# Three adaLN tiles go from early to late pairs of the first feed-forward block, on top of earlier w2 rows and a new order

## The chip, the cores and the metric

One core of one Trainium2 chip runs the program. The metric is device time in microseconds (us). The profile names five engines: TensorE (PE, with its weight loads as PEld), VectorE (DVE), ScalarE (ACT), GpSimd (POOL) and SyncE (SP). All data come by DMA; SP issues most of the loads, POOL those of the adaLN matrix.

## What is computed

Two layers of an encoder over 256 tokens of width 1024, in float32. Each layer is a half-weighted SwiGLU block, a mixer, and another such block, and every sub-layer takes a shift, a scale and a gate from the condition vector:

```
cond = jax.nn.silu(c)
for layer in range(DEPTH):
    mod = (cond @ ada_w[layer] + ada_b[layer]).reshape(B_, N_MOD, D)
    sh1, sc1, g1, sh2, sc2, g2, sh3, sc3, g3 = [mod[:, i] for i in range(N_MOD)]
    h = modulate(rmsnorm(x, norm_g[layer, 0]), sh1, sc1)
    x = x + 0.5 * g1[:, None, :] * swiglu(h, ff_w13[layer, 0], ff_w2[layer, 0])
    ...
```

Here swiglu(h, w13, w2) is (silu(a) * b) @ w2, with a and b the two halves of h @ w13. Every nine-part `mod` is a matrix-vector product with a matrix of 1024 x 9216.

## The kernel before

**Numbers in two parts.** Each matmul operand is split into a high and a low part. ACT makes the high part (`split_hi`, L765; `w2_high`, L861; `u_high`, L857) and DVE subtracts to get the low one (`split_lo`, L1193; `w2_low`, L1199; `u_low`, L1215). PE then does three products: high by high, high by low, low by high.

**The first feed-forward block (FFN 0).** The hidden width 2816 is cut into eleven pairs of 128-wide rows, 0 to 10. In pair p, PE multiplies with two pieces of w13 of 1 MB (`w13(0, p, 0)` and `w13(0, p, 1)`, L1796). Between the two it transposes the hidden product u of pair p - 1 (`u_transpose`, L1958). Behind them it multiplies two rows of w2 of 512 KB each, rows 2p - 2 and 2p - 1 (`w2`, L1993 to L1998). So PE needs in turn from DVE: `u_mul(p - 1)` (L1209) for the transpose, then `u_low(p - 1)` for the first w2 row. Pairs 0 to 2 are worked out ahead, in four quarters of the input columns (`first_pairs`), while x is normed. The last pair, 10, is done one half of the tokens at a time. Its first transpose, that of pair 9, comes after only half of a piece.

**adaLN tiles.** A 1024-long part of `mod` is a sum over eight tiles of 128 x 1024. DVE multiplies a tile by one column of cond and adds it to a sum (`ada_tile`, L1256; the first tile of a sum is a plain product, L1253, or adds to a prepared sum, L1251). FFN 0 has 40 tiles, numbered 0 to 39 here: five sums g2 to g6. `ADA_COUNT[0]` says how many belong to each of the pairs 3 to 9. Within a pair, DVE does the first two behind `u_mul`, the next two behind `w2_low(2p - 1)`, and the rest at the end. Sums g2, g4 and g6 stand in the buffer `acc`, g3 and g5 in `xn`. One pair after a sum is complete, PE adds up its partitions, in one half behind the transpose of u and one behind the second piece of w13. g2 is a gate row (L2015, L2016), and ACT copies each of its halves out (`gate_copy`, L798). The others are columns, and DVE reduces them (L1316, L1320). The first tile of g4 overwrites `acc`, so it waits on `gate_ps` until PE has read both halves of g2.

**The ring of tiles.** The tiles lie in four buffers. POOL issues the load of tile n + 4 once DVE has used tile n (L658).

**Loads by SP.** SP issues loads in program order, and waits for a free buffer at each. Rows of w2 have four buffers, so row q waits until PE has used row q - 4. The pieces of w13 have seven.

Of the kernel before, what the change touches and what calls it, by code (L numbers as in the profile page):

```python
# [42 lines left out]
ACT = mybir.ActivationFunctionType  # L43
# [10 lines left out]
LAST = PAIRS - 1  # L54
VECTORS = (0, 1, 2, 3, 4, 6, 7, 5, 8, 9, 10, 15, 16, 11, 13, 12, 14, 17)
ADA_FIRST = [2, 8, 13, 17]
ADA_COUNT = [{3: 5, 4: 5, 5: 6, 6: 6, 7: 6, 8: 6, 9: 6}, {p: 5 for p in range(2, 10)},
             {p: 4 for p in range(2, 10)}, {2: 4, 3: 4}]

ACC_IN_XN = (1, 3, 5, 9, 11, 13, 15)  # L60
# [218 lines left out]
def build_program(nc, x_in, c_col, ada_w, ada_bT, norm_gT, ff_w13, ff_w2, w_in, w_out, a_qk_norm,  # L279
# [3 lines left out]
    with ctx:  # L283
# [29 lines left out]
        bias = arena[:, 0:4096].rearrange("p (t h r c) -> p t h r c", t=TT, h=B_HEADS, r=ROWS)  # L313
# [80 lines left out]
        def turned_pair(q, kk):  # L394

            return x_turned[:, 2 * q + kk, :]
# [117 lines left out]
        def _(sp):  # L514
# [82 lines left out]
                load_w2(0, q)  # L597
            for f in range(4):
                for p in range(PAIRS):
                    if (f, p) == (0, 1):  # L600
                        load_w2(0, 4)
                        load_w2(0, 5)
                    load_until(2 * (FFN_PAIR[f] + p) + 1)
                    if (f, p) == (0, 5):
                        sp.wait_ge(hlo_done, HLO[0] + 16)
# [9 lines left out]
                    if (f, p) == (1, 0):  # L615
                        sp.wait_ge(tp_fill, tp_head(3))
                    if 2 * p + 2 < NC:
                        if f or p > 1:
                            load_w2(f, 2 * p + 2)
                            load_w2(f, 2 * p + 3)  # L620
                    elif f < 3:
                        load_w2(f + 1, 0)
                        load_w2(f + 1, 1)
# [135 lines left out]
        def _(act):  # L759
# [202 lines left out]
            def first_high(q):  # L962
# [3 lines left out]
                for kk in range(2):  # L966
                    j = 2 * q + kk
                    nc.scalar.activation(hT_hi[:, j, :], turned_pair(q, kk), ACT.Identity, bias=modc[:, 0, j:j + 1],
                                         scale=acol[:, 0, j:j + 1]).then_inc(hhi_done, 2)
            def first_modulated(q):  # L970

                for kk in range(2):
                    j = 2 * q + kk
                    nc.scalar.activation(x_mod[:, j, :], turned_pair(q, kk), ACT.Identity, bias=modc[:, 0, j:j + 1],
                                         scale=acol[:, 0, j:j + 1]).then_inc(first_mod, 1)

            norm_squares(0, 0)
            norm_squares(0, 1)
# [3 lines left out]
                                     ps[:, TURN_BANK[q], :], ACT.Copy).then_inc(x_copied, 1)  # L982
            for q in range(QUARTERS):
                unit_high(q, 0)
                unit_high(q, 1)
                first_high(q)
                unit_high(q, 2)
                if q > 1:
                    first_modulated(q)
            w2_high(0)  # L990
            w2_high(1)
            silu(0, 0)
# [190 lines left out]
        def _(dve):  # L1183
# [224 lines left out]
            def ffn(f):  # L1408

                Q0, n0 = NC * f, 2 * FFN_PAIR[f]  # L1410
                for p in range(0 if f else FIRST, LAST):
# [9 lines left out]
                    split_lo(n0 + 2 * p + (2 if p else 3))  # L1421
                    if p:
                        w2_low(Q0 + 2 * p - 1)
                    for tile in tiles[2:4]:
                        ada_tile(*tile)
                    if p:
                        u_low(f, p - 1)
                    if g is not None:
                        mod_half(g, 0, spare_bank(f, p) + 1)
# [100 lines left out]
            for q in range(QUARTERS):  # L1530
                first_columns(q)
                if q == 0:
                    first_modulated(q)
                unit_low(q, 0)
                if q == 0:
                    first_low(q)
                unit_low(q, 1)
                if q == 1:
                    first_modulated(q)
                if q:  # L1540
                    first_low(q)
                if q < QUARTERS - 1:
                    for j in summed_tiles(q + 1):
                        first_tile(q + 1, j)
                unit_low(q, 2)
# [234 lines left out]
        def _(pe):  # L1780
# [99 lines left out]
            def first_pairs():  # L1880
# [7 lines left out]
                for q in range(QUARTERS - 1):  # L1888
                    for i in range(FIRST):
                        unit_high_part(q, i)  # L1890
                    for i in range(FIRST):
                        unit_low_part(q, i)
                    unit_second(q, 0)
                    pe.wait_ge(mod_red, q + 1)
                    first_rows(q + 1, PE_TILES[q + 1])
                    unit_second(q, 1)
                    first_sum(q + 1)
                    unit_second(q, 2)
                for i in range(FIRST):
                    unit_high_part(QUARTERS - 1, i)  # L1900
# [545 lines left out]
```

## Time and profile before

| | |
|---|---|
| median of 3 runs | 935.15 us (934.95 to 935.85) |
| the profiled execution, and its span | 934.99 us, 932.9 us |
| PE busy | 922.3 us of the span |
| DVE busy | 709.7 us |
| ACT busy | 460.8 us |
| HBM read | 237.48 MB |
| granted TensorE clock | 1.00 |

PE is busy in nearly all of the span, so what it does not do at once is seen as a few gaps between matmuls. The profile names the engine that ended each gap. A row of the timeline gives the start, the length, the engine, the line, and the number of instructions that were merged. In brackets stands the idle time before it and what ended it. Successive instructions of an engine overlap by some 0.1 us, so the step from one start to the next is a better price than the length.

### The profile page before, as it was taken

The page shows a single profiled execution, that of the slowest core. Times are in us where ns is not written, and L with a number is a line of the kernel's source. Part 1 is how long each engine was busy: PE and PEld are TensorE (multiplying, and loading weights), DVE is VectorE, ACT ScalarE, POOL GpSimd, SP SyncE. Part 2 cuts the span into 40 slices and gives each one's busy share as a digit, 9 for nine tenths or more (in the row PEclk, how much of TensorE's full clock was granted, in tenths as well). Part 3 has the DMA queues.
Part 4 walks back from the last instruction along what each step waited for, and adds up shares of the span by engine and source line. Part 5 has one row for each costly group of instructions (what it writes and reads, how often), then busy time and mean ns, then how long its engine had stood idle before and what let it go on. Part 6 is the DMA issues. An engine that isn't in the chain of part 4 may idle for free.

```text
span 932.9 us, 11280 instructions
## 1 busy us (share of the span) xinstructions
PE 922.3 (99%) x4381; PEld 760.7 (82%) x4381; DVE 709.7 (76%) x715; ACT 460.8 (49%) x643; POOL 111.4 (12%) x177
## 2 busy tenths in 40 slices
PE   9999999999999999999999999999999999999998
PEld 7778788888878888888888888888888888888886
DVE  5886999986979868798887779788767888553544
ACT  4374543445767757343443474452564572443421
POOL 1010112101531100111111001111100110000000
PEclk9999999999999999999999999999999999999999
DMA  9999989977644668999999459986776498565221
GB/s 318 348 376 369 387 295 332 367 249 212 241 146 169 226 204 282 332 317 347 336 310 340 145 185 322 322 286 220 261 255 219 152 339 281 181 199 163 89 91 46
DMA packets 151765, 239.27 MB, mean 256 GB/s; under 512 B 14752, under 2 KB 114848, under 8 KB 151584
## 3 DMA queue, kind: packets, MB, share of 16 engines
q1 hardware_dynamic: 132272, 169.17, 54.6%
q0 software_dynamic: 18864, 69.21, 20.5%
q8 instruction: 35, 0.57, 0.3%
q10 hardware_dynamic: 576, 0.17, 0.1%
q14 instruction: 18, 0.15, 0.0%
HBM read 237.48 MB, written 1.05 MB: 256 GB/s over the span
## 4 chain that ended last, share of the span: by engine, by line
PE 65%; DVE 2%; ACT 1%; issue 1%; POOL 0%; DVEq 0%; POOLq 0%; ACTq 0%
PE ps L1796 42%; PE ps L1993 6%; PE ps L1994 6%; PE ps L1998 6%; PE ps L1958 2%; PE ps L2255 1%; PE ps L1788 1%; PE ps L2008 0%; DVE acc L1256 0%; DVE xn L1343 0%; PE ps L2122 0%; DVE x L1347 0%; PE ps L1915 0%; PE ps L1914 0%; PE ps L1924 0%
## 5 line engine op out<-in xcount | busy, mean ns | idle before, releaser
L1796 PE MATMUL ps<-hi,hT_hi 128*128 128x512 f32 (+1 forms) x788 | 310.7, 394 | 0.8 <-DVE hT_hi L1391 0.8
L1796 PE MATMUL ps<-hi,hT_lo 128*128 128x512 f32 (+1 forms) x788 | 306.0, 388 | 0.0
L1796 PE MATMUL ps<-lo,hT_hi 128*128 128x512 f32 (+1 forms) x772 | 299.2, 388 | 0.0
L1796 PEld LDWEIGHTS ps<-hi,hT_hi 128*128 128x128 f32 x788 | 148.1, 188 | 31.2 <-issue 2.6
L1796 PEld LDWEIGHTS ps<-hi,hT_lo 128*128 128x128 f32 x788 | 148.0, 188 | 30.9 <-DVE hT_lo L1394 0.2
L1193 DVE TENSOR_TENSOR lo<-raw,hi 128x2048 fp32r<-128x2048 f32 (+1 forms) x69 | 155.3, 2256 | 22.3 <-ACT hi L765 22.2
L1796 PEld LDWEIGHTS ps<-lo,hT_hi 128*128 128x128 f32 x772 | 145.2, 188 | 28.7 <-issue 0.2
L765 ACT ACTIVATE hi<-raw 128x2048 fp32r<-128x2048 f32 (+1 forms) x69 | 130.4, 1891 | 9.3 <-DMA raw<-in_ff_w 5.1
L658 POOL DMA_DIRECT2D ada<-in_ada_w x128 | 69.1, 540 | 470.1 <-DVE acc L1256 177.4
L1256 DVE SCALAR_TENSOR_TENSOR acc<-ada,cond,acc 128x1024 f32<-128x1024 f32 x70 | 89.7, 1282 | 9.0 <-DMA ada<-in_ada_w 4.9
L1193 DVE TENSOR_TENSOR lo<-arena,hi 128x2048 fp32r<-128x2048 f32 x29 | 66.4, 2288 | 13.9 <-ACT hi L765 13.9
L857 ACT ACTIVATE u_hi<-ps 128x512 fp32r<-128x512 f32 x20 | 12.0, 600 | 128.9 <-PE ps L1958 128.9
L857 ACT ACTIVATE arena_r<-ps 128x512 fp32r<-128x512 f32 x20 | 12.0, 599 | 113.3 <-PE ps L1958 113.3
L1993 PE MATMUL ps<-arena_r 128*128 128x512 f32 x160 | 63.4, 396 | 0.0
L1993 PE MATMUL ps<-hi,u_hi 128*128 128x512 f32 x160 | 63.2, 395 | 0.0
L1994 PE MATMUL ps<-lo,arena_r 128*128 128x512 f32 x160 | 62.3, 390 | 0.0
L1994 PE MATMUL ps<-lo,u_hi 128*128 128x512 f32 x160 | 62.3, 390 | 0.0
L1199 DVE TENSOR_TENSOR lo<-raw,arena_r 128x1024 fp32r<-128x1024 f32 x44 | 53.6, 1220 | 10.4 <-ACT arena_r L861 10.4
L765 ACT ACTIVATE hi<-arena 128x2048 fp32r<-128x2048 f32 x29 | 55.4, 1910 | 1.3 <-PE ps L1796 1.3
L1199 DVE TENSOR_TENSOR lo<-raw,hi 128x1024 fp32r<-128x1024 f32 x44 | 53.6, 1219 | 2.4 <-ACT hi L861 2.4
L1256 DVE SCALAR_TENSOR_TENSOR xn<-ada,cond,xn 128x1024 f32<-128x1024 f32 x42 | 53.8, 1282 | 2.1
L861 ACT ACTIVATE arena_r<-raw 128x1024 fp32r<-128x1024 f32 x44 | 46.2, 1052 | 12.7 <-DMA raw<-in_ff_w 12.7
(235 smaller groups left out, 1200.0 us busy)
## 6 DMA issues: line engine op xcount, KB each, us to landing
ada<-in_ada_w POOLq DMA_DIRECT2D x128, 512.0 KB, 6.8
raw<-in_ff_w SPq DMA_DIRECT2D x51, 1024.0 KB, 8.0
raw<-in_ff_w SPq DMA_DIRECT2D x96, 512.0 KB, 6.9
arena<-in_ff_w SPq DMA_DIRECT2D x29, 1024.0 KB, 7.8
raw<-in_w_in SPq DMA_DIRECT2D x12, 1024.0 KB, 5.1
ada<-in_ada_w SPq DMA_DIRECT2D x8, 512.0 KB, 8.4
arena<-in_ada_w SPq DMA_DIRECT2D x8, 512.0 KB, 8.8
raw<-in_w_out SPq DMA_DIRECT2D x4, 1024.0 KB, 6.1
```

Source lines behind the costliest of these rows:

```text
L658: pool.dma_start(ada[:, j % ADA_RING, :], ada_v[layer][:, j, v * D:(v + 1) * D]).then_inc(ada_in[j % ADA_RING], 16)
L765: nc.scalar.activation(hi, src, ACT.Copy).then_inc(hi13_done, 1)
L857: nc.scalar.activation(u_split(pair)[0][:, :], ps[:, turn_bank(f, p), :], ACT.Copy).then_inc(uhi_done, 1)
L861: nc.scalar.activation(hi2(Q), raw2[:, Q % 4, :], ACT.Copy).then_inc(hi2_done, 1)
L1193: ins = V.tensor_tensor(lo, src, hi.bitcast(F32), ALU.subtract)
L1199: V.tensor_tensor(lo2(Q), raw2[:, Q % 4, :], hi2(Q).bitcast(F32), ALU.subtract).then_inc(lo2_done, 1)
L1256: V.scalar_tensor_tensor(dst, w, cond[:, j:j + 1], dst, ALU.mult, ALU.add).then_inc(ada_used, 1)
L1796: ins = mm(out, a, b, start=first and m == 0, stop=last and m == len(pairs) - 1, skip_group_check=shared)
L1958: ins = nc.tensor.transpose(dst, u_of(f, p)[:, t, q * P:(q + 1) * P], ident[:, :])
L1993: mm(ps[:, 2 * t + h, :], uh, wh, start=first, stop=False)
L1994: mm(ps[:, 2 * t + h, :], uh, wl, start=False, stop=False)
L1998: ins = mm(ps[:, 2 * t + h, :], ul, wh, start=False, stop=last)
```

## The change

Four things change, all in FFN 0. First, `ADA_COUNT[0]` gives pairs 3 and 4 three and four tiles in place of five and five, and pairs 7, 8 and 9 seven in place of six. Second, SP issues rows 6 and 7 of w2 ahead of the pieces of pair 2's turn, and rows 8 and 9 ahead of those of pair 3's. Third, DVE does `u_low` before the middle two tiles of a pair, and no longer after them. Fourth, in the quarters of `first_pairs`: ACT's first high part of quarter 1 goes ahead of a split, the modulated input of quarters 2 and 3 moves from ACT to DVE, and PE's column sum goes ahead of one group of matmuls in quarter 0.

```diff
-ADA_COUNT = [{3: 5, 4: 5, 5: 6, 6: 6, 7: 6, 8: 6, 9: 6}, {p: 5 for p in range(2, 10)},
+ADA_COUNT = [{3: 3, 4: 4, 5: 6, 6: 6, 7: 7, 8: 7, 9: 7}, {p: 5 for p in range(2, 10)},
...
-                    if (f, p) == (0, 1):
-                        load_w2(0, 4)
-                        load_w2(0, 5)
+                    if f == 0 and 1 <= p <= 3:
+                        load_w2(0, 2 * p + 2)
+                        load_w2(0, 2 * p + 3)
                     load_until(2 * (FFN_PAIR[f] + p) + 1)
...
-                        if f or p > 1:
+                        if f or p > 3:
...
             for q in range(QUARTERS):
                 unit_high(q, 0)
+                if q == 1:
+                    first_high(q)
                 unit_high(q, 1)
-                first_high(q)
+                if q != 1:
+                    first_high(q)
                 unit_high(q, 2)
-                if q > 1:
-                    first_modulated(q)
...
+                    if f == 0 and p:
+                        u_low(f, p - 1)
                     for tile in tiles[2:4]:
                         ada_tile(*tile)
-                    if p:
+                    if f and p:
                         u_low(f, p - 1)
...
                 unit_low(q, 1)
-                if q == 1:
+                if q:
                     first_modulated(q)
-                if q:
                     first_low(q)
...
                     first_rows(q + 1, PE_TILES[q + 1])
+                    if q == 0:
+                        first_sum(q + 1)
                     unit_second(q, 1)
-                    first_sum(q + 1)
+                    if q:
+                        first_sum(q + 1)
                     unit_second(q, 2)
```

On DVE, the first place is the start of pair 6 (`u_buf` is `u_mul(5)`, `u_lo` or `arena_r` is `u_low`, `lo` is a split, `xn` and `acc` are sums). Before, it reads:

```order
L1209 TENSOR_TENSOR u_buf<-s_buf,ps 128x512 [waits uT_done,silu_done]
L1253 TENSOR_SCALAR acc<-ada,cond 128x1024 [waits gate_ps,ada_in0]
L1256 SCALAR_TENSOR_TENSOR acc<-ada,cond,acc 128x1024 [waits ada_used,ada_in1]
L1193 TENSOR_TENSOR lo_49<-raw,hi 128x2048 [waits hi13_done]
L1199 TENSOR_TENSOR lo_50<-raw,arena_r 128x1024 [waits hi2_done]
L1256 SCALAR_TENSOR_TENSOR acc<-ada,cond,acc 128x1024 [waits ada_used,ada_in2]
```

After the change, the same stretch of DVE reads:

```order
L1204 TENSOR_TENSOR u_buf<-s_buf,ps 128x512 [waits uT_done,silu_done]
L1251 SCALAR_TENSOR_TENSOR xn<-ada,cond,xn 128x1024 [waits ada_used,ada_in1]
L1251 SCALAR_TENSOR_TENSOR xn<-ada,cond,xn 128x1024 [waits ada_used,ada_in2]
L1188 TENSOR_TENSOR lo_49<-raw,hi 128x2048 [waits hi13_done]
L1194 TENSOR_TENSOR lo_50<-raw,arena_r 128x1024 [waits hi2_done]
L1210 TENSOR_TENSOR arena_r<-ps,arena_r 128x512 [waits uhi_done]
L1251 SCALAR_TENSOR_TENSOR xn<-ada,cond,xn 128x1024 [waits ada_used,ada_in3]
L1248 TENSOR_SCALAR acc<-ada,cond 128x1024 [waits gate_ps,ada_in0]
L1188 TENSOR_TENSOR lo_49<-raw,hi 128x2048 [waits hi13_done]
```

The tile that waits on `gate_ps` (tile 16) moved from right behind `u_mul(5)` to behind `u_low(5)`. Since g2 is now complete one pair later, PE's gate halves moved from pair 5 to pair 6 as well.

The second place on DVE is the turn from pair 8 to pair 9. The number in `ada_in` is the ring buffer of the tile. Before, it reads:

```order
L1320 TENSOR_TENSOR modc<-mraw,adab 128x8 [waits mod_red]
L1253 TENSOR_SCALAR acc<-ada,cond 128x1024 [waits mod_ps,ada_in0]
L1256 SCALAR_TENSOR_TENSOR acc<-ada,cond,acc 128x1024 [waits ada_used,ada_in1]
L1209 TENSOR_TENSOR u_buf<-s_buf,ps 128x512 [waits uT_done,silu_done]
L1256 SCALAR_TENSOR_TENSOR acc<-ada,cond,acc 128x1024 [waits ada_used,ada_in2]
L1256 SCALAR_TENSOR_TENSOR acc<-ada,cond,acc 128x1024 [waits ada_used,ada_in3]
L1193 TENSOR_TENSOR lo_49<-raw,hi 128x2048 [waits hi13_done]
```

After the change, it reads:

```order
L1315 TENSOR_TENSOR modc<-mraw,adab 128x8 [waits mod_red]
L1251 SCALAR_TENSOR_TENSOR xn<-ada,cond,xn 128x1024 [waits ada_used,ada_in2]
L1251 SCALAR_TENSOR_TENSOR xn<-ada,cond,xn 128x1024 [waits ada_used,ada_in3]
L1248 TENSOR_SCALAR acc<-ada,cond 128x1024 [waits mod_ps,ada_in0]
L1204 TENSOR_TENSOR u_buf<-s_buf,ps 128x512 [waits uT_done,silu_done]
L1251 SCALAR_TENSOR_TENSOR acc<-ada,cond,acc 128x1024 [waits ada_used,ada_in1]
L1251 SCALAR_TENSOR_TENSOR acc<-ada,cond,acc 128x1024 [waits ada_used,ada_in2]
L1188 TENSOR_TENSOR lo_49<-raw,hi 128x2048 [waits hi13_done]
L1194 TENSOR_TENSOR lo_50<-raw,hi_51 128x1024 [waits hi2_done]
```

Four tiles stood between two splits, and now there are five. The fifth uses the same buffer as the first of them. The turn from pair 7 to pair 8 has the same five, with the mixer's set-up between them.

On SP, the third place is the loads of pairs 1 to 4 (rows of w2 are 128x1024, pieces 128x8x256), as the difference:

```order
 L557 DMA raw<-in_ff_w 128x1024 x2
 L543 DMA raw<-in_ff_w 128x8x256 x2
+L557 DMA raw<-in_ff_w 128x1024 x2
 L543 DMA arena<-in_ff_w 128x8x256 x2
 L557 DMA raw<-in_ff_w 128x1024 x2
 L543 DMA arena<-in_ff_w 128x8x256
-L543 DMA raw<-in_ff_w 128x8x256
-L557 DMA raw<-in_ff_w 128x1024 x2
-L543 DMA raw<-in_ff_w 128x8x256 x2
+L543 DMA raw<-in_ff_w 128x8x256 x3
 L557 DMA raw<-in_ff_w 128x1024 x2
```

Rows 6 and 7 now go ahead of two pieces in `arena`, and rows 8 and 9 ahead of one piece in `arena` and one in `raw`.

## Rows read from the trace of the kernel before

**Rows 1.** Waits of PE in the whole span: total us, times, longest.

```profile
PE ps L1998 <- DVE arena_r L1215: 1.5, 1, 1.5
```

**Rows 2.** Windows by pair (3 to 6, 8, 9): length, PE, PEld, DVE, ACT, POOL, clock, DMA.

```profile
71.56:88.37 16.81, 16.81 (x78) 13.91 (x76) 11.85 (x9) 4.66 (x4) 2.16 (x4) 1.00 1.07 374
88.37:107.50 19.13, 17.31 (x77) 13.76 (x76) 16.11 (x14) 12.06 (x11) 2.82 (x5) 1.00 1.06 376
107.50:125.24 17.74, 17.74 (x81) 14.66 (x80) 17.43 (x15) 7.67 (x8) 3.78 (x7) 1.00 1.05 376
125.24:142.97 17.73, 17.73 (x85) 14.73 (x84) 16.93 (x16) 6.69 (x6) 3.24 (x6) 1.00 0.70 235
...
159.78:177.48 17.70, 17.70 (x85) 14.74 (x84) 17.35 (x16) 6.82 (x6) 3.24 (x6) 1.00 0.98 357
177.48:195.21 17.73, 17.73 (x85) 14.73 (x84) 16.43 (x15) 6.82 (x6) 3.24 (x6) 1.00 1.00 372
```

**Rows 3.** Timeline of ACT: the high part of w2's row 6.

```profile
90.11 1.06 ACT L861 ACTIVATE arena_r<-raw 128x1024 fp32r<-128x1024 f32 x1 [10.06 <-DMA raw<-in_ff_w]
```

**Rows 4.** Timeline of SP: the issue of w2's rows 6 and 7.

```profile
74.88 5.28 SPq L557 DMA_DIRECT2D raw<-in_ff_w x2
```

**Rows 5.** Timeline of DVE in `first_pairs`: the low part of quarter 3.

```profile
53.33 0.69 DVE L1296 TENSOR_TENSOR hT_lo<-xn,hT_hi 128x512 fp32r<-128x512 f32 x1 [0.93 <-ACT xn L974]
```

**Rows 6.** Timeline of ACT: copy of the gate's second half.

```profile
119.98 0.60 ACT L798 ACTIVATE gate<-ps 128x512 f32<-128x512 f32 x1 [2.56 <-PE ps L2016]
```

**Rows 7.** Timeline of PE in pair 10: transposes of pair 9's u, then its own.

```profile
197.94 0.60 PE L1958 MATMUL ps<-ident,u_buf 128*128 128x128 f32 x4
...
202.97 0.39 PE L1958 MATMUL ps<-ident,u_buf 128*128 128x128 f32 x2
```

**Rows 8.** Timeline of DVE from tile 16 to the end of `u_mul(9)`.

```profile
124.58 0.81 DVE L1253 TENSOR_SCALAR acc<-ada,cond 128x1024 f32<-128x1024 f32 x1
...
126.70 2.28 DVE L1193 TENSOR_TENSOR lo<-raw,hi 128x2048 fp32r<-128x2048 f32 x1
128.91 1.22 DVE L1199 TENSOR_TENSOR lo<-raw,arena_r 128x1024 fp32r<-128x1024 f32 x1
130.04 2.67 DVE L1256 SCALAR_TENSOR_TENSOR acc<-ada,cond,acc 128x1024 f32<-128x1024 f32 x2
...
137.69 0.69 DVE L1316 TENSOR_REDUCE mraw<-ps 128x4 f32<-128x512 f32 x1 [0.45 <-PE ps L2008]
...
151.49 2.29 DVE L1193 TENSOR_TENSOR lo<-raw,hi 128x2048 fp32r<-128x2048 f32 x1 [1.11 <-ACT hi L765]
...
157.42 0.15 DVE L1506 TENSOR_SCALAR bnorm<-bnorm 128x1 f32<-128x1 f32 x1
...
159.10 0.68 DVE L1209 TENSOR_TENSOR u_buf<-s_buf,ps 128x512 f32<-128x512 f32 x1
...
173.53 0.75 DVE L1253 TENSOR_SCALAR acc<-ada,cond 128x1024 f32<-128x1024 f32 x1
174.39 1.29 DVE L1256 SCALAR_TENSOR_TENSOR acc<-ada,cond,acc 128x1024 f32<-128x1024 f32 x1
175.59 0.68 DVE L1209 TENSOR_TENSOR u_buf<-s_buf,ps 128x512 f32<-128x512 f32 x1
176.19 2.67 DVE L1256 SCALAR_TENSOR_TENSOR acc<-ada,cond,acc 128x1024 f32<-128x1024 f32 x2
...
184.46 1.28 DVE L1256 SCALAR_TENSOR_TENSOR acc<-ada,cond,acc 128x1024 f32<-128x1024 f32 x1 [1.07 <-DMA ada<-in_ada_w]
...
194.18 2.29 DVE L1193 TENSOR_TENSOR lo<-raw,hi 128x2048 fp32r<-128x2048 f32 x1
```

**Rows 9.** Timeline of POOL: the load of tile 37.

```profile
175.97 0.54 POOL L658 DMA_DIRECT2D ada<-in_ada_w  x1 [0.85 <-DVE acc L1256]
```

**Rows 10.** Loads of adaLN tiles, issue to landing, in 140:195.

```profile
DMA to landing us min/median/max: 4.2/6.7/8.5
```

**Rows 11.** The same in 155:195.

```profile
DMA to landing us min/median/max: 5.9/7.3/8.5
```

More of the change, by code:

```diff
@@ L969, in first_high @@
                                          scale=acol[:, 0, j:j + 1]).then_inc(hhi_done, 2)
[L970 to L975, printed above, removed]
             norm_squares(0, 0)
```

## The prediction

> **What bounds the kernel now.** I read the waits of PE first. PE is hardly ever idle, and its longest wait in the whole span is one of 1.5 us for DVE's `u_low` in FFN 0 [rows 1]. The windows by pair show what that place costs. Pair 3 and pair 4 give PE the same work, but pair 3 takes 16.81 us and pair 4 takes 19.13, so 2.32 us are lost in pair 4 [rows 2]. The timeline of ACT shows why. ACT waits 10.06 us for row 6 of w2, until 90.11 [rows 3]. SP issued that row only at 74.88, behind two pieces of w13 [rows 4]. ACT works in order, so pair 3's silu stands behind the wait, DVE's `u_mul(3)` behind the silu, and a whole train of DVE work behind that.
>
> The second thing to see is how full DVE is. In pairs 5 to 9 it is busy for 15.3 to 17.4 us of some 17.7, while PE takes its full time [rows 2]. From tile 16 at 124.58 to the end of `u_mul(9)` at 194.18 it stands still for only 0.45 + 1.11 + 1.07 = 2.63 us [rows 8]. And `u_mul(9)` ends at 194.18 for a transpose at 197.94 [rows 7, 8]. So DVE reaches pair 10 with 3.8 us in hand, and this reserve is what the change spends.
>
> **What it gives back early.** Row 6 of w2 is now issued as soon as its buffer is free, ahead of two pieces, and fewer tiles ask for the DMA at that time. In the old order 2 MB of pieces lie in front of it, 5.6 us at the 374 GB/s of that window [rows 2]. So I expect it at 80 to 84 us in place of 90. Pair 3's silu can't come before PE ends its second piece, which is a third of a pair ahead of 88.37, at about 82.8; so it is then late by little or nothing. `u_mul(3)` follows some ten us before PE wants it, and `u_low(3)` comes ahead of two tiles. Both waits of pair 4 go: -2.32 us. The pieces that now lie behind (11 to 14) are not wanted until pair 5 and later, from about 105 us on.
>
> At the start, DVE waits 0.93 us in quarter 3 for a product that ACT makes in its own order behind a split [rows 5]. DVE now makes it itself. Against that stands its own time for the product, and ACT's reordering in quarter 1 delays a split that DVE wants. The bounds are 0 and 0.93; I take 0.3.
>
> **What it does to DVE.** From here on I compare two clocks that start at one event: the moment when both halves of gate g2 have been read. The order of after puts the sum of g2 in pair 6, because its eighth tile falls into pair 5. Tile 16, which overwrites `acc`, stands right behind `u_low(5)` and one tile. PE's gate halves come behind the transpose and behind the second piece. Before, the second one was done 119.98 - 107.50 = 12.48 us into its pair [rows 2, 6]. DVE is there much earlier. `u_low` can start some 7 us into a pair (a third of 16.81 for the first piece, then the transposes and ACT's copy), so DVE stands still for close to 4 us at tile 16 and drops the lead that it had just won. Whatever came before pair 6 no longer counts, and the two engines run from this event as follows.
>
> *PE*, from the gate's second half in pair 6 to the transpose of u in pair 10: pairs with a sum take 17.74, 17.73, 17.70 and 17.73 us (the gate's and three columns' [rows 2]). Less 12.48 at the front, plus 197.94 - 195.21 = 2.73 into pair 10 [rows 7], this is 61.2 us.
>
> *DVE*, from tile 16 to the end of `u_mul(9)`: the same tiles 16 to 39 and the same splits as before, which took 194.18 - 124.58 - 2.63 = 66.97 us [rows 8]. One split (2.21), one `w2_low` (1.13) and one `u_low` (0.6, as `u_mul` from 175.59 to 176.19) now come ahead of tile 16 [rows 8]. That leaves 63.0 us.
>
> So `u_mul(9)` is late by 63.0 - 61.2 = 1.8 us, even if DVE never waits in all that time.
>
> **What the ring adds.** Tile n + 4 is loaded only when tile n has been used. The trace shows one whole turn. Tile 33 begins at 174.39 and ends 1.29 later, at 175.68. POOL issues the load of tile 37 at 175.97, 0.29 later, and DVE begins tile 37 at 184.46, after an idle 1.07 us [rows 8, 9]. That turn had over 7 us of other DVE work as cover, and the cover was too short. After the change, seven tiles in a pair stand as two, two and three. Two turns have far less cover:
>
> - Tile 23 to tile 27, over the turn of pairs 7 and 8: two tiles (0.86 for a sum's first, as 173.53 to 174.39, and 1.20, as 174.39 to 175.59), the set-up (159.10 - 157.42 = 1.68), `u_mul` (0.60), one more tile (2.67 - 1.28 = 1.39). That is 5.7 us [rows 8].
> - Tile 30 to tile 34, over the turn of pairs 8 and 9: a tile (1.3), a sum's first (0.7), `u_mul` (0.6), a tile (1.39). That is 4.0 us.
>
> From issue to landing a tile takes 5.9 to 8.5 us in this stretch, 7.3 in the middle [rows 11]. A little earlier single ones land in 4.2 [rows 10]. With 7.3, DVE waits 0.29 + 7.3 - 5.7 = 1.9 us at tile 27 and 0.29 + 7.3 - 4.0 = 3.6 us at tile 34, together 5.5. At 4.2 it is 0.5, at 8.5 it is 7.9. I take 7.3, since DMA is at a share of 0.98 to 1.00 in pairs 8 and 9 [rows 2], and the load of tile 34 falls into the same phase of a pair as the one above.
>
> A rule of the Trainium skill speaks against these waits. "DMA: Bandwidth & Descriptors", section "Anatomy of one DMA — SWDGE (gpsimd) path", puts such a load at a fixed 2.0 us and its bytes at 436 GB/s. For 512 KB that is an estimate of 3.2 us, which would hide both turns and give 934.7. The trace of before doesn't agree: no tile in the late pairs landed in less than 4.2 us, and half took 6.7 or more [rows 10].
>
> **Pair 10.** Between the two transposes of pair 10, 197.94 and 202.97, PE has 5.0 us of work [rows 7]. DVE has a split, two `w2_low`, a `u_low` and a half `u_mul`, together 2.2 + 1.1 + 1.1 + 0.6 + 0.4 = 5.4 us. Before, it had the lead for them. I add 0.4, with bounds of 0 and 0.6. After FFN 0 nothing differs, and PE is busy without a gap of note, so the shift stays.
>
> **Sum.** Against the profiled execution of 934.99 us, 0.16 below the median of the runs: -2.32 - 0.3 + 1.8 + 5.5 + 0.4 = +5.1. This gives 940.1 us.
>
> **Rivals.**
>
> 1. *The loads come in time* (not slower). If a tile lands in 4.0 us or less, the ring's waits are at most 0.3, and the sum is 934.99 - 2.62 + 1.8 + 0.3 + 0.4 = 934.9. The pause of DVE at tile 16 speaks for it, since tiles are then asked for less, and pair 6 had a share of only 0.70 [rows 2]. Against it: in the late pairs the bytes are the same or more. It decides below 5.6 us from issue to landing; there the waits are 2.1 and the time is 936.9, within 0.2% of before. With nothing hidden or lost at all it is the 934.7 above.
> 2. *DVE keeps up* (faster). The 1.8 us are the difference of two sums of over 60. If DVE's is 2 to 3% too high, as where I charge waits that merge, and the loads land early too, only -2.62 is left: 932.4. Against it: DVE's sum is taken whole from one stretch of the trace, not put together from single prices.
> 3. *Row 6 still holds up pair 4.* If DMA serves it late, as the two queues share the engines, the 2.32 don't come back, and the time is 942.4.
> 4. *PE runs at its lower clock behind the long wait.* The granted clock is 1.00 in all pairs [rows 2], but no wait there was longer than 1.5 us [rows 1], and now one of some 4 us is due. A matmul steps by 0.23 us, as 72 of them fill a pair of 16.81; if it takes ten at twice that to come back (an assumption), it is 2.3 us more: 942.4. "TensorE: Matmul & The Clock Gate" of the Trainium skill, section "What's actually happening", has the clock at half rate by default and released by activity; before shows no such fall within FFN 0.
>
> **Chances.** The forecast, with loads of 5.6 to 8.5 us and a time of 936.9 to 942.6: 0.65. Rival 1: 0.15. Rival 2: 0.10. Rivals 3 and 4: 0.05 each. A measurement of this kernel can tell about 0.2% from no change, which is 1.9 us. So: slower 0.75, the same 0.15, faster 0.10. The range of 934.7 to 942.6 holds the forecast, rival 1 and part of 3 and 4, and leaves out rival 2. The forecast's own range is 936.9 to 942.6.
>
> **What would show it.** In the profile of the changed kernel: pair 4 takes 16.8 us, and ACT no longer waits 10 us for w2. DVE waits for PE's L2011 or for its gate before tile 16, by some 4 us, in pair 6. DVE waits twice for `ada`, about 2 and 3.6 us, at the turns of pairs 7 to 8 and 8 to 9. PE waits for `u_buf` in pairs 9 and 10, the longest some 4 us, and for `u_low(8)` between them; these waits add up to 7 or 8 us. The forecast is wrong if tile 16 does not wait, if loads land in under 5.6 us, or if `u_mul(9)` ends before PE's half piece of pair 10.

## The result, and the profile of the changed kernel

| | before | changed |
|---|---|---|
| median of 7 runs | 935.15 us (934.95 to 935.96) | 938.0 us (937.16 to 940.16) |
| ratio | | 1.0035, 95% interval 1.0025 to 1.0044 |
| the profiled execution, its span | 934.99 us, 932.9 us | 940.11 us, 938.0 us |
| mean granted TensorE clock in it | 1.00 | 0.994 |

The change makes the kernel 0.35% slower. Its runs lie at 937.16, 937.67, 937.97 and 938.0 us with a mean granted clock of 0.997 or 0.998, and at 940.11, 940.11 and 940.16 with 0.994 to 0.996; the profile is of one at 940.11, so what it loses by the clock must be told apart from what the change does in every run.

The windows by pair show where the time went. These are pairs 4 and 6 to 9 of the changed kernel (the columns are those of [rows 2]).

```profile
89.13:105.94 16.81, 16.81 (x77) 13.90 (x76) 12.00 (x11) 6.70 (x6) 2.15 (x4) 1.00 1.06 375
...
122.75:140.48 17.73, 17.73 (x81) 14.66 (x80) 13.67 (x12) 7.67 (x8) 2.15 (x4) 1.00 0.67 225
140.48:158.33 17.85, 17.85 (x86) 14.65 (x84) 17.44 (x17) 6.81 (x6) 3.66 (x7) 1.00 0.97 332
158.33:182.12 23.79, 20.75 (x85) 16.79 (x84) 21.69 (x28) 6.81 (x6) 4.95 (x10) 0.86 0.90 315
182.12:199.82 17.70, 17.70 (x85) 14.73 (x84) 15.61 (x15) 6.82 (x6) 2.78 (x6) 1.00 0.99 364
```

Pair 4 takes 16.81 us where it took 19.13 [rows 2]. Pair 8 takes 23.79 where it took 17.70, a loss of 6.09 us at one place, and the granted clock there is 0.86. Pair 9 is back at 17.70.

The timeline of ACT has w2's row 6 ready early, with no wait in brackets, where it had 10.06 us [rows 3].

```profile
80.71 1.04 ACT L861 ACTIVATE arena_r<-raw 128x1024 fp32r<-128x1024 f32 x1
```

The waits of PE in the whole span (total us, times, longest) name one long wait, and it is not for `u_buf` or `u_low`.

```profile
PE ps L2007 <- DVE mraw L1311: 3.0, 1, 3.0
PE ps L1832 <- DVE ones_r L1519: 1.3, 1, 1.3
...
PE ps L1823 <- DVE acc L1265: 0.6, 1, 0.6
PE ps L1853 <- ACT hT_hi L968: 0.6, 2, 0.4
PE ps L1862 <- DVE hT_lo L1291: 0.5, 1, 0.5
```

L2007 is the column sum of an adaLN vector. PE transposes its second half into the bank of the first, so it must wait until DVE has reduced the first half (`mraw`, L1311). This is sum g4, in pair 8. The timeline of PE at that wait, in parts:

```profile
173.34 1.11 PE L2007 MATMUL ps<-ident,acc 128*128 128x128 f32 x4 [3.04 <-DVE mraw L1311]
174.11 0.78 PE L1992 MATMUL ps<-arena_r 128*128 128x512 f32 x1
...
175.11 0.63 PE L1992 MATMUL ps<-arena_r 128*128 128x512 f32 x1
175.53 0.63 PE L1993 MATMUL ps<-lo,arena_r 128*128 128x512 f32 x1
...
179.62 0.40 PE L1993 MATMUL ps<-lo,arena_r 128*128 128x512 f32 x1
179.85 0.39 PE L1992 MATMUL ps<-arena_r 128*128 128x512 f32 x1
```

After the wait matmuls step by 0.43 us, and by 0.23 again only from 179.62 on. The window from 174.11 has a granted clock of 0.50, the 1.2 GHz level (so has the stretch from 173.34 to 174.11):

```profile
174.11:179.37 5.26, 5.26 (x14) 4.11 (x13) 5.12 (x6) 1.87 (x2) 0.46 (x1) 0.50 0.76 288
```

So the 6.09 us are 3.04 us of waiting and the other 3.05 us of work at the lower clock. The timeline of DVE shows how its reduction came to be late.

```profile
95.84 0.69 DVE L1210 TENSOR_TENSOR arena_r<-ps,arena_r 128x512 fp32r<-128x512 f32 x1 [4.71 <-ACT arena_r L857]
112.65 0.69 DVE L1210 TENSOR_TENSOR u_lo<-ps,u_hi 128x512 fp32r<-128x512 f32 x1 [4.41 <-ACT u_hi L857]
135.29 0.75 DVE L1248 TENSOR_SCALAR acc<-ada,cond 128x1024 f32<-128x1024 f32 x1 [3.95 <-PE ps L2015]
...
164.88 1.28 DVE L1251 SCALAR_TENSOR_TENSOR xn<-ada,cond,xn 128x1024 f32<-128x1024 f32 x1 [1.74 <-DMA ada<-in_ada_w]
...
169.42 0.69 DVE L1210 TENSOR_TENSOR arena_r<-ps,arena_r 128x512 fp32r<-128x512 f32 x1
170.02 2.67 DVE L1251 SCALAR_TENSOR_TENSOR xn<-ada,cond,xn 128x1024 f32<-128x1024 f32 x2
172.60 0.68 DVE L1311 TENSOR_REDUCE mraw<-ps 128x4 f32<-128x512 f32 x1
...
183.14 1.28 DVE L1251 SCALAR_TENSOR_TENSOR acc<-ada,cond,acc 128x1024 f32<-128x1024 f32 x1 [0.68 <-DMA ada<-in_ada_w]
188.83 0.69 DVE L1210 TENSOR_TENSOR u_lo<-ps,u_hi 128x512 fp32r<-128x512 f32 x1 [1.07 <-ACT u_hi L857]
...
200.73 0.68 DVE L1204 TENSOR_TENSOR u_buf<-s_buf,ps 128x512 f32<-128x512 f32 x1
```

The first three rows are pairs 4, 5 and 6, the others pairs 8 and 9 and the turn to pair 10. DVE is ahead in pairs 4 and 5 (it stands at `u_low` for ACT), stands 3.95 us at tile 16 for the gate, and then works without a gap except for 1.74 us at tile 27, which is not yet there. In pair 8 it does its splits, `u_low` and two tiles, and only then the first reduction, at 172.60. PE had been ready since 170.30 (173.34 less 3.04). PE's own loss then gives DVE time: `u_mul(9)` at 200.73 is in time for the transpose at 202.54, and PE waits for `u_buf` nowhere. At tile 34 DVE waits only 0.68 us. POOL issued that load at 178.91, so it took 4.2 us, in a stretch in which the DMA engines had a share of only 0.69:

```profile
178.91:183.14 4.23, 4.23 (x19) 3.46 (x18) 3.55 (x4) 0.00 (x0) 1.99 (x4) 0.94 0.69 207
```

SP issued the next two rows of w2 only from 179.58 on, since PE's stop had kept their buffers full.

One more difference lies ahead of pair 3, which starts at 72.33 in place of 71.56 [rows 2]. The windows of the first quarters show that the clock fell there too:

```profile
30.00:40.00 10.00, 9.37 (x48) 7.36 (x46) 9.24 (x15) 3.26 (x5) 0.00 (x0) 0.97 1.10 348
40.00:50.00 10.00, 10.00 (x46) 8.29 (x44) 8.87 (x13) 3.47 (x4) 0.00 (x0) 0.86 1.09 362
```

### The profile page after: what moved, and what is told of

Same layout as the page of the kernel before. It is cut to its first block, busy times and chain, and to the rows that moved or that the text cites. A ratio compares the mean times of both kernels' runs of the same rounds, so it can differ in the third digit from the quotient of the medians.

```text
span 938.0 us, 11282 instructions
## 1 busy us (share of the span) xinstructions
PE 926.3 (99%) x4381; PEld 764.4 (81%) x4381; DVE 710.9 (76%) x719; ACT 458.4 (49%) x639; POOL 109.8 (12%) x177
## 4 chain that ended last, share of the span: by engine, by line
PE 65%; DVE 2%; ACT 1%; issue 1%; POOL 0%; DVEq 0%; POOLq 0%; ACTq 0%
PE ps L1792 41%; PE ps L1992 6%; PE ps L1997 6%; PE ps L1993 6%; PE ps L1957 2%; PE ps L2254 1%; PE ps L1784 1%; PE ps L2007 0%; DVE acc L1251 0%; DVE xn L1338 0%; PE ps L2121 0%; DVE x L1342 0%; PE ps L1913 0%; PE ps L1914 0%; PE ps L1923 0%
## 5 line engine op out<-in xcount | busy, mean ns | idle before, releaser
L849 ACT ACTIVATE s_buf<-ps 128x512 f32<-128x512 f32 x39 | 23.2, 595 | 57.3 <-PE ps L1792 55.1
```

What stands on the lines that cost most here:

```text
L849: nc.scalar.activation(s_of(f, p)[:, :, :], ps[:, z:z + 2, 0:256], ACT.Silu).then_inc(silu_done, 1)
```

## The experiments

Twelve more kernels were measured. The table gives ratios to the runs of before on the same chip; 0.0010 is 0.94 us. Not all ran on the same chip, so ratios compare better than medians. "Tile counts" are those of pairs 3 to 9. The last four load two tiles only in part (below), so their sums g5 and g6 are not those of the kernel.

| kernel | w2 rows | `u_low` | start | tile counts | median us | ratio (interval) |
|---|---|---|---|---|---|---|
| changed | new | new | new | 3 4 6 6 7 7 7 | 938.0 | 1.0035 (1.0025 to 1.0044) |
| counts_back | new | new | new | 5 5 6 6 6 6 6 | 934.06 | 0.9982 (0.9974 to 0.9990) |
| gate_pair5 | new | new | new | 3 5 5 6 7 7 7 | 938.88 | 1.0039 (1.0026 to 1.0052) |
| reduce_first | new | new | new | 3 4 6 6 7 7 7 | 939.93 | 1.0045 (1.0032 to 1.0058) |
| start_only | old | old | new | 5 5 6 6 6 6 6 | 935.63 | 1.0003 (0.9994 to 1.0011) |
| rows_ulow | new | new | old | 5 5 6 6 6 6 6 | 932.91 | 0.9976 (0.9967 to 0.9985) |
| rows_only | new | old | old | 5 5 6 6 6 6 6 | 933.73 | 0.9977 (0.9968 to 0.9985) |
| rows_ulow_modul | new | new | one of three | 5 5 6 6 6 6 6 | 932.89 | 0.9973 (0.9963 to 0.9984) |
| rows_counts | new | old | old | 3 4 6 6 7 7 7 | 939.51 | 1.0047 (1.0032 to 1.0062) |
| small_loads | new | new | new | 3 4 6 6 7 7 7 | 936.32 | 1.0012 (1.0002 to 1.0021) |
| gate5_small | new | new | new | 3 5 5 6 7 7 7 | 936.03 | 1.0006 (0.9996 to 1.0016) |
| reduce_small | new | new | new | 3 4 6 6 7 7 7 | 938.84 | 1.0033 (1.0020 to 1.0047) |
| lead_kept | new | old | old | 3 5 5 6 7 7 7 | 934.09 | 0.9989 (0.9980 to 0.9998) |

### Is it the tiles? (counts_back)

```diff
-ADA_COUNT = [{3: 3, 4: 4, 5: 6, 6: 6, 7: 7, 8: 7, 9: 7}, ...
+ADA_COUNT = [{3: 5, 4: 5, 5: 6, 6: 6, 7: 6, 8: 6, 9: 6}, ...
```

> The change with the old tile counts (5, 5, 6, 6, 6, 6, 6) and all its other parts. Theory A (the seven-tile pairs and the gate's wait make DVE late in the late pairs, and that is the whole loss): tile 16 no longer waits 3.95 us, PE's wait of 3.0 us in pair 8 is gone, pair 4 still takes 16.8 us, and the time is 935.15 - 2.3 + 0.8 (the start) = 933.6. Rival B (the new place of u_low, which makes DVE wait 4 to 5 us in pairs 4 and 5, makes it late whatever the counts): a wait of PE for DVE of 2 us or more stays in pairs 7 to 10, and the time is 935.5 or more.

934.06 us, with no PE wait in pairs 7 to 10: theory A. The moved tiles alone cost what the kernel loses, 0.0053 of the time or 5.0 us by the ratios, and the other parts gain 1.7. How the 5.0 us grow with each moved tile was not measured: no run has just one seven-tile pair.

### The start (start_only)

The edit puts only the three new orders of the first quarters into the kernel before.

> The kernel before with the three new orders of the first quarters alone. Theory A (they lose time, as the changed kernel's trace shows: its pair 3 starts at 72.33 in place of 71.56): +0.8 us, 935.9, with the lower clock for some 3 us near 40 us. Rival B (the loss in that trace is a fall of the clock by chance, and the orders as such gain 0.3 to 0.6 us): 934.6 to 934.9 in most runs.

935.63 us, between the two theories: no difference from before that these runs can show. Its profile has the waits of the changed kernel at the start, but no fall of the clock:

```profile
30.00:40.00 10.00, 9.38 (x48) 7.25 (x46) 9.22 (x15) 3.24 (x5) 0.00 (x0) 1.00 1.10 348
40.00:50.00 10.00, 9.92 (x50) 7.90 (x50) 9.22 (x15) 3.58 (x5) 0.00 (x0) 1.00 1.09 362
```

Its first transpose of u starts at 58.56 us, against 58.75 in before: 0.2 us sooner. The time can't show this, since w2's row 6 is still late here: PE waits 0.78 us for `u_buf` in pair 4, where before had 0.31, and starts pair 5 at 107.61, after the 107.50 of before. In the changed kernel that transpose starts at 59.52. Over all profiles the picture is this: of the eight kernels with all three orders, five show a granted clock under 0.90 in some window of ten us between 20 and 60, and their first transpose is at 59.4 to 59.8; the other three have it at 58.4 to 58.6. Of the six without all three (before among them), none shows a fall, and the transpose is at 58.1 to 58.8. So without a fall the new start is not measurably sooner or later than the old one, and with all three orders a fall of the clock often costs about 1 us. Eight and six executions are few, and what sets the fall off was not tested.

### Is it the pause at the gate? (gate_pair5)

```diff
-ADA_COUNT = [{3: 3, 4: 4, 5: 6, 6: 6, 7: 7, 8: 7, 9: 7}, ...
+ADA_COUNT = [{3: 3, 4: 5, 5: 5, 6: 6, 7: 7, 8: 7, 9: 7}, ...
```

> The change with counts 3, 5, 5, 6, 7, 7, 7, so that sum g2 ends in pair 4 and its gate stands in pair 5 again; the three late pairs keep seven tiles. Theory A (half of DVE's lateness is the wait of 3.95 us at tile 16): that wait is gone, DVE reaches pair 8 about 2.4 us earlier against PE, PE's wait of 3.0 us in pair 8 falls to 0.6 or less, TensorE's clock does not fall there, and the time is 935.0 to 935.6. Rival B (seven tiles in a pair are too many by themselves, so DVE is late all the same): PE still waits 2 us or more in pairs 8 to 10 and the time is 937 or more.

938.88 us: my theory fell. The pause of 3.95 us is gone, and nothing is gained. The waits of DVE and of PE in its timelines show why:

```profile
162.01 1.28 DVE L1251 SCALAR_TENSOR_TENSOR xn<-ada,cond,xn 128x1024 f32<-128x1024 f32 x1 [1.21 <-DMA ada<-in_ada_w]
183.06 1.29 DVE L1251 SCALAR_TENSOR_TENSOR acc<-ada,cond,acc 128x1024 f32<-128x1024 f32 x1 [3.46 <-DMA ada<-in_ada_w]
```

```profile
170.47 0.66 PE L2007 MATMUL ps<-ident,acc 128*128 128x128 f32 x4 [1.45 <-DVE mraw L1311]
191.53 0.66 PE L2007 MATMUL ps<-ident,xn 128*128 128x128 f32 x4 [3.11 <-DVE mraw L1311]
```

PE loses less in pair 8 (1.45 us). DVE wants tile 34 just as long behind the issue of its load as in the changed kernel, 3.55 us, but the load took 7.0 us and not 4.2, so DVE waits 3.46 us for it, as [rows 11] had led me to expect (3.6). The window from its issue has the DMA engines at a share of 0.91, where the changed kernel had 0.69:

```profile
176.05:183.06 7.01, 7.01 (x37) 5.90 (x36) 3.55 (x4) 0.54 (x2) 2.15 (x4) 1.00 0.91 307
```

SP had issued the two rows of w2 at 173.92 here. That the quieter DMA made the load of the changed kernel quick is inferred from these rows, not tested. PE then waits 3.11 us at the next sum, in pair 9. The clock stays at 1.00 behind that wait:

```profile
191.53:197.00 5.47, 5.47 (x26) 4.61 (x27) 5.33 (x6) 2.87 (x2) 0.17 (x1) 1.00 1.00 330
```

### Is it the reduction's place? (reduce_first)

```diff
                     if f == 0 and p:
                         u_low(f, p - 1)
+                        if g is not None:
+                            mod_half(g, 0, spare_bank(f, p) + 1)
                     for tile in tiles[2:4]:
                         ada_tile(*tile)
...
-                    if g is not None:
+                    if f and g is not None:
                         mod_half(g, 0, spare_bank(f, p) + 1)
```

> The change, and in FFN 0 DVE's first reduction of a column sum goes ahead of the middle two tiles. Theory A (DVE is late as a whole, so a wait that is taken away in pair 8 comes back later): the wait of 3.0 us falls to 0.5 and the fall of the clock behind it goes, but PE waits some 0.6 us in pair 9 and 2 to 3 us for u_mul(9) in pair 10; the time is 936.5 to 938. Rival B (the loss is only the place of that one reduction): no PE wait over 0.6 us stays in pairs 8 to 10 and the time is 934 to 935.

The wait goes where theory A sends it: 0.91 us is left in pair 8, and 2.44 us appear at the transpose of u in pair 10.

```profile
171.02 0.66 PE L2009 MATMUL ps<-ident,acc 128*128 128x128 f32 x4 [0.91 <-DVE mraw L1311]
...
200.89 0.66 PE L1959 MATMUL ps<-ident,u_buf 128*128 128x128 f32 x4 [2.44 <-DVE u_buf L1204]
```

The time is not what A said (936.5 to 938): the median is 939.93, and the profiled run has 938.53. Moving the reduction moves the wait and does not shorten it.

### The other parts, alone and together (rows_ulow, rows_only, rows_ulow_modul)

```diff
-                    if (f, p) == (0, 1):
-                        load_w2(0, 4)
-                        load_w2(0, 5)
+                    if f == 0 and 1 <= p <= 3:
+                        load_w2(0, 2 * p + 2)
+                        load_w2(0, 2 * p + 3)
...
-                        if f or p > 1:
+                        if f or p > 3:
```

This is rows_only. rows_ulow adds the earlier `u_low`, and rows_ulow_modul also lets DVE make the modulated input of quarters 2 and 3.

> Before, with w2's rows 6 to 9 loaded early and u_low ahead of the middle two tiles; the tile counts and the orders at the start are those of before. Theory A (the gain of 1.4 that the change has beside the tiles is pair 4's 2.32 us, and the three orders at the start cost the difference): pair 4 takes 16.8 us and the time is 935.4 - 2.3 = 933.1, between 932.8 and 933.5. Rival B (the orders at the start cost nothing, and part of the 2.32 us comes back as new waits further on): 934.0, as with all the orders and the old counts.

> Before, with w2's rows 6 to 9 loaded early and nothing else changed. Theory A (the rows alone give back pair 4's 2.32 us, and u_low's earlier place gives nothing by itself): 932.8 to 933.3, as with both. Rival B (the silu comes in time, but u_low behind two tiles still comes late for PE in pair 4, since DVE carries five tiles in that pair): PE waits 0.5 to 1.5 us for u_low in pair 4, and the time is 933.5 to 934.6.

> Before, with the early rows of w2, the earlier u_low, and the modulated input of quarters 2 and 3 made by DVE in place of ACT; the other two orders at the start are left as they were. Theory A (this takes away DVE's wait of 0.93 us in quarter 3 and gains part of it, and it is one of the other two orders that costs the 1.15 us by which the kernel with all of them stands above the one with none): 932.4 to 932.9. Rival B (DVE's own time for the product delays the low parts that PE waits for): 933.4 to 934.1, with PE waits of 0.5 us for them before 45.

rows_ulow has 932.91 us, as theory A said. The windows of pairs 3 and 4 in rows_ulow:

```profile
71.30:88.10 16.80, 16.80 (x78) 13.90 (x76) 16.46 (x14) 9.06 (x8) 2.90 (x6) 1.00 1.06 380
88.10:104.90 16.80, 16.80 (x77) 13.90 (x76) 14.24 (x12) 7.64 (x7) 2.49 (x5) 1.00 1.06 381
```

The rows alone have the same ratio (0.9977), although the median of 933.73 lies in rival B's range; the profile shows no wait for `u_low` in pair 4, which is A's picture, and before itself had a median of 935.7 on that chip. So the early rows account for the gain of the change, and `u_low`'s place gives nothing that these runs can show. rows_ulow_modul (932.89) is in theory A's range and B is out, but it can't be told from rows_ulow. Its first transpose of u starts at 58.10 us, 0.39 before that of rows_ulow, while kernels with the old start lie 0.44 apart among themselves (58.31 to 58.75). What DVE saves there stays open between 0 and 0.4. The three are the best versions found, 0.23 to 0.27% faster than before, and can't be told from each other.

### `u_low`'s place with the new counts (rows_counts)

The edit is rows_only with the new `ADA_COUNT`.

> Before, with the early rows of w2 and the new tile counts; u_low stays behind the middle two tiles, and the start is that of before. Theory A (DVE has too much to do in the seven-tile pairs, and u_low's place does not matter for that): PE waits some 3 us for a sum's first reduction in pair 8 as in the changed kernel, and the time is 937.2 to 938.3. Rival B (u_low's early place keeps DVE from getting ahead, since it stands 4.7 and 4.4 us still there in pairs 4 and 5; with the old place DVE enters pair 7 with 1 to 2.5 us more in hand): the wait in pair 8 is 0.5 to 2 us, and the time 935.0 to 936.5.

939.51 us, more than either theory gave. B is out: `u_low`'s old place alone does not help. The timelines of DVE and of PE show the same chain, with a larger wait at tile 34:

```profile
134.07 0.75 DVE L1253 TENSOR_SCALAR acc<-ada,cond 128x1024 f32<-128x1024 f32 x1 [5.20 <-PE ps L2016]
...
185.59 1.29 DVE L1256 SCALAR_TENSOR_TENSOR acc<-ada,cond,acc 128x1024 f32<-128x1024 f32 x1 [4.65 <-DMA ada<-in_ada_w]
```

```profile
171.82 0.66 PE L2008 MATMUL ps<-ident,acc 128*128 128x128 f32 x4 [2.00 <-DVE mraw L1316]
...
194.05 0.93 PE L2008 MATMUL ps<-ident,xn 128*128 128x128 f32 x4 [4.35 <-DVE mraw L1316]
```

Here the clock fell again, behind 4.35 us (a window of 190 to 200 has 0.83).

### The ring alone (small_loads)

```diff
+                    rows = 16 if n - 2 * KT in (27, 34) else 128
-                    pool.dma_start(ada[:, j % ADA_RING, :], ada_v[layer][:, j, v * D:(v + 1) * D]
+                    pool.dma_start(ada[:rows, j % ADA_RING, :], ada_v[layer][:rows, j, v * D:(v + 1) * D]
```

> The changed kernel, but of tiles 27 and 34 only 16 of the 128 rows are loaded, so sums g5 and g6 are worked out with stale numbers in the other rows; DVE does the same instructions. Theory A (the ring makes the lateness: DVE's 1.74 us at tile 27 are handed on to the reduction in pair 8, and so to PE): DVE no longer waits at either tile, PE's wait in pair 8 falls from 3.0 to about 1.3 us, and the time is 936.0 to 936.6; less by up to 2.9 more where the clock no longer falls behind the wait. Rival B (seven tiles are too many by themselves, and a DVE that comes earlier to the next wait gives the 1.74 us back there, as it did without the wait at the gate): 937.4 to 938.3.

936.32 us: theory A. DVE's wait at tile 27 is gone and PE's wait in pair 8 is halved:

```profile
PE ps L2008 <- DVE mraw L1312: 1.5, 1, 1.5
```

By the ratios the ring costs 0.0023, or 2.2 us, and by the medians 1.7. The edit also takes 0.9 MB off the DMA, which is not told apart from the two waits. Against counts_back 2.3 us (medians) are still lost.

### What is left without the ring (gate5_small, reduce_small, lead_kept)

The three combine edits shown above with the small loads.

> The changed kernel with the gate back in pair 5 (counts 3, 5, 5, 6, 7, 7, 7) and only 16 of the 128 rows of tiles 27 and 34 loaded, so that sums g5 and g6 hold stale numbers in the other rows; DVE does the same instructions. Neither the gate nor the ring can hold DVE up now. Theory A (the gate's pause costs nothing as long as a ring wait stands behind it, but once the ring is out of the way the 4 us pause is DVE's reserve for the seven-tile pairs, whose work exceeds PE's by 1.8 us): no PE wait over 0.5 us in pairs 7 to 10, and 933.9 to 934.8. Rival B (u_low, which now stands ahead of two tiles and waits for ACT, takes DVE's lead away in any case): a wait of about 1.5 us in pair 8 as with the gate in pair 6, and 935.8 to 936.7.

> The changed kernel with each sum's first reduction ahead of the middle two tiles, and only 16 of the 128 rows of tiles 27 and 34 loaded, so that sums g5 and g6 hold stale numbers in the other rows. Theory A (DVE has 1.8 us more to do than PE from the gate on, so that a wait taken from the reduction stands at u_mul(9) or at the second reduction instead): PE waits 1 to 2 us in pairs 8 to 10 altogether, and the time is 935.4 to 936.4. Rival B (what is left without the ring's waits, 2.2 us against the kernel with the old counts, is the reduction's place behind two tiles): no PE wait over 0.5 us, and 934.0 to 934.9.

> Before, with the early rows of w2, the gate in pair 5 (counts 3, 5, 5, 6, 7, 7, 7), u_low behind the middle two tiles as before, the start of before, and only 16 of the 128 rows of tiles 27 and 34 loaded, so that sums g5 and g6 hold stale numbers in the other rows. Gate, ring and u_low's new place are all out of the way. Theory A (DVE then keeps the lead that three and five tiles give it, and the 1.8 us by which the seven-tile pairs exceed PE's time come out of it): no PE wait over 0.5 us in pairs 7 to 10, and 932.8 to 934.0, as with the early rows alone. Rival B (DVE's lead is capped in any case, now where it waits for the high part of a w2 row, 4.9 us in pair 5 with the early rows alone): PE waits 1 to 2 us in pairs 8 to 10, and the time is 934.5 to 936.0.

**gate5_small** has 936.03 us. Theory A is out, and the time is theory B's. DVE's lead is taken away at `u_low`, which in its new place stands ahead of the tiles and waits for ACT. But the ring is not quite out of the way either, since tile 34 still makes DVE wait 1.42 us, and PE waits 0.42 us in pair 8 and 1.07 in pair 9 in place of B's 1.5 in pair 8. So `u_low` is not shown to be the only cause. The timelines of its DVE and PE:

```profile
130.29 0.69 DVE L1211 TENSOR_TENSOR arena_r<-ps,arena_r 128x512 fp32r<-128x512 f32 x1 [3.41 <-ACT arena_r L858]
147.10 0.69 DVE L1211 TENSOR_TENSOR u_lo<-ps,u_hi 128x512 fp32r<-128x512 f32 x1 [1.82 <-ACT u_hi L858]
...
181.05 1.29 DVE L1252 SCALAR_TENSOR_TENSOR acc<-ada,cond,acc 128x1024 f32<-128x1024 f32 x1 [1.42 <-DMA ada<-in_ada_w]
```

```profile
189.52 0.66 PE L2008 MATMUL ps<-ident,xn 128*128 128x128 f32 x4 [1.07 <-DVE mraw L1312]
```

**reduce_small** shows the prediction's picture least disturbed. Its profile has no wait of PE for a reduction and one for `u_mul(9)`:

```profile
198.20 0.66 PE L1960 MATMUL ps<-ident,u_buf 128*128 128x128 f32 x4 [2.43 <-DVE u_buf L1205]
```

Rival B is out. Theory A holds in the profiled run (935.72 us, clock 1.00), except that the wait is 2.43 and not 1 to 2. In the time it misses: the median of 938.84 is outside its range, and the five other runs have clocks of 0.995 to 0.998 and 937.88 to 940.06 us. By the ratios this place of the reduction is even 2.0 us slower than that of small_loads.

**lead_kept** has 934.09 us, just over the end of theory A's range, with one wait in pair 9, over A's 0.5:

```profile
187.76 0.66 PE L2009 MATMUL ps<-ident,xn 128*128 128x128 f32 x4 [0.76 <-DVE mraw L1317]
```

B is out by the time, and DVE waits no longer than 2.13 us at a time between 60 and 212. With the gate and `u_low` out of the way and of the ring only 1.98 us left, at tile 34, DVE brings enough lead into the seven-tile pairs, and 0.4 us (medians) to 1.1 us (ratios) are left against rows_only. From gate5_small to lead_kept 1.6 us are gained by the ratios. How much of that is `u_low`'s place and how much the start was not measured apart.

## Why the prediction was right, and where not

The sign was right, and so was the chain: DVE drops its lead at the gate, has more to do than PE from there on, and the ring adds to it. The place where PE feels it and the size of the ring's waits were wrong, and the median of 938.0 is 2.1 us under the forecast. That 940.1 is also the time of the profiled execution is chance, since its 5.1 us are made up otherwise. In that profile PE waits for `u_buf` nowhere, where some 4 us were forecast, and tile 34's load landed in less than 5.6 us, which the prediction had named as a sign of being wrong. Step by step:

- **Pair 4 (-2.32 us): right.** 16.81 us, and rows_only shows that the early rows are the cause (0.9977, that is -2.2 us).
- **The start (-0.3): wrong in the changed kernel's profile,** which loses 0.8, with the clock at 0.86 in 40 to 50. Where the clock held, in start_only, 0.2 was gained, which is within what such executions differ by.
- **The wait at tile 16 (close to 4): right** at 3.95. That DVE drops its lead there is right too, but as a cause it is not enough: in gate_pair5 ring waits take its place, in gate5_small `u_low`.
- **PE's 61.2 us and DVE's 63.0: right.** From the gate's second half, read at 135.22, to the transpose at 202.54 are 67.3 us; less the 6.09 lost in pair 8, 61.2. DVE, from 135.29 to the end of `u_mul(9)` at about 201.33, takes 66.0; less its waits of 1.74, 0.68 and 1.07, 62.5. That makes 1.3 us where 1.8 were forecast. reduce_small shows what follows when nothing else intervenes: 2.43 us at `u_mul(9)`, with 0.40 and 0.95 of ring waits still in it.
- **The ring (+5.5): mis-sized.** Tile 27 waits 1.74 us (1.9 was forecast) and tile 34 waits 0.68 (3.6 was forecast), together 2.4. The cover was as forecast (5.5 and 3.8 us against 5.7 and 4.0), and so was the load of tile 27 with 7.0 us; that of tile 34 took 4.2 in place of 7.3, behind PE's stop. Where PE lost less in pair 8, the forecast 3.6 or more came out: 3.46 in gate_pair5, 4.65 in rows_counts. In the time the ring is worth 1.7 to 2.2 us.
- **The place where PE feels it: wrong.** I let PE and DVE meet only at `u_mul` in pairs 9 and 10 and at `u_low(8)` between them. But PE also waits for DVE inside each pair with a column sum: its second half stands behind DVE's first reduction, which stands behind `u_low` and two tiles. That meeting comes a pair and a half sooner, so the lateness shows there, in pair 8, and later meetings find DVE in time. The wait is 3.0 us, not 7 or 8 in sum, and the clock behind it costs as much again.
- **Pair 10 (+0.4): right in size by chance, wrong in place and cause.** From the pair's start to its second transpose nothing is lost (199.82 to 207.58, as 195.21 to 202.97 [rows 2, 7]). Later, the 36 matmuls from 209.19 on (12 with the last two rows of w2, 24 with w13) take 8.60 us where they took 8.18. The long step is at the first one that needs the low part of pair 10's own u, at 209.94. DVE made that late because ACT had the last row of w2 late: ACT waited 0.90 us for its load, where before had no wait. The first row is from before, the other two from the changed kernel:

```profile
201.62 1.05 ACT L861 ACTIVATE hi<-raw 128x1024 fp32r<-128x1024 f32 x1
207.23 1.06 ACT L861 ACTIVATE hi<-raw 128x1024 fp32r<-128x1024 f32 x1 [0.90 <-DMA raw<-in_ff_w]
208.33 1.23 DVE L1194 TENSOR_TENSOR lo<-raw,hi 128x1024 fp32r<-128x1024 f32 x1 [1.51 <-ACT hi L861]
```

rows_ulow has a like wait of ACT there (1.00 us) with the old counts, so the moved tiles need not be its cause.

- **Rival 4 (the clock, 2.3 us, chance 0.05): happened** in the profiled execution, with about 3.05 us. Three of the seven runs, at 940.1 to 940.2 us, lie 2.1 to 3.0 us above the four others, with a lower mean clock; whether it fell at the same place in all three can't be seen without their profiles.
- **Rival 1 (loads in time): half true of the loads, wrong in the time.** Tile 34's load landed in 4.2 us, tile 27's in 7.0. With the ring's waits all but taken away the kernel still isn't as fast as before (1.0012), where rival 1 had 934.9. Rival 2 (DVE keeps up) is out by the 3.04 us that PE waits for DVE, and rival 3 by pair 4.
- **The ends of the range.** The forecast is counted from 934.99 us and the ends from the median of 935.15, by which 936.9 should be 936.8. Nothing hangs on it.

By the ratios the whole difference of 0.0035 (3.3 us) goes in these steps: -2.2 for the early rows and `u_low` (rows_ulow), +0.6 for the orders at the start (counts_back against rows_ulow; not clear of noise), +2.8 for the moved tiles without the ring's long waits (small_loads against counts_back), and +2.2 for those waits (the changed kernel against small_loads). What the clock costs behind waits of PE is inside the last two. Each carries an uncertainty of about 1 us from the intervals. Against my sum that is -2.3, -0.3, +2.2 (1.8 and 0.4) and +5.5.

## What to carry to other kernels

When an engine with little slack gets more work, list every place where the bound engine waits for it and take the earliest, since the lateness shows there first and a later one sees only what comes on top (in gate_pair5 3.11 us in pair 9, behind a new ring wait). A pause that another wait would fill costs nothing by itself: taking away the gate's pause gained nothing by itself, and most of the loss was gone only in lead_kept, where tile 27's wait, `u_low`'s new place and the new start were gone too. Split such a change, since here its one useful part (four loads issued earlier) is worth 2.2 us alone.

## What the runs showed of the hardware

**The clock falls behind waits of PE, but not always.** In the changed kernel PE stood still for 3.04 us, and the clock was at 0.50 for the 6.0 us behind it (173.34 to 179.37). In rows_counts it was at 0.54 for 3.3 us behind a wait of 4.35 us; behind 3.11 us in gate_pair5 and 2.43 us in reduce_small it stayed at 1.00. At the start it fell in some executions where the waits are only some 0.5 us. The kernels with long waits of PE in the late pairs also have runs several us apart (reduce_small: 935.72 to 940.06), while rows_ulow, with none over 0.3 us behind the first quarters, stays between 932.64 and 933.64. That the clock makes the whole of that spread is not shown.

**A small load of a busy queue is only a little sooner.** The loads of the adaLN matrix in lead_kept, 150 to 190 (KB each, median us from issue to landing):

```profile
ada<-in_ada_w POOLq DMA_DIRECT2D x12, 512.0 KB, 6.5
ada<-in_ada_w POOLq DMA_DIRECT2D x2, 64.0 KB, 5.1
```

An eighth of the bytes lands 1.4 us sooner, and tile 34 still made DVE wait 1.98 us there. In the other three kernels with such loads, the same window has 4.4 to 5.2 us for 64 KB and 6.0 to 6.7 for 512 KB. "DMA: Bandwidth & Descriptors" of the Trainium skill, section "Anatomy of one DMA — SWDGE (gpsimd) path", adds a fixed 2.0 us to the bytes at 436 GB/s, an estimate of 2.2 us for 64 KB. These runs do not agree with it, with the DMA engines at a share of 0.94 in that window.
